# Loading the scale chunks of w_ada ahead of the shift chunks in an eight-core block kernel

**Trace summary.** One profiled execution on the slowest core, in us unless ns is written; L12 is line 12 of the kernel. 1 busy time (PEld: TensorE's weight loads), 2 busy tenths in 40 slices (PEclk: granted clock), 3 DMA queues, 4 the chain that ended last, 5 costly groups with the idle time before them and its releaser, 6 DMA issues.

```text
span 623.8 us, 10522 instructions; the slowest of 8 cores (614.1 to 623.8 us)
## 1 busy us (share of the span) xinstructions
PE 559.0 (90%) x3390; PEld 494.8 (79%) x3390; DVE 437.6 (70%) x581; ACT 327.9 (53%) x494; POOL 242.3 (39%) x167
## 2 busy tenths in 40 slices
PE   3689789999999999976877998998999997999993
PEld 0346668888878887755867998998999997999993
DVE  0566768788786878777899586566455689749762
ACT  2326746666666666554494741436566644433432
POOL 1005315554646556464580632286000346715000
PEclk9787978888888889989977998999999999999997
DMA  7994243424332433360423313352433565797501
GB/s 232 331 356 145 76 167 102 126 76 136 111 122 101 136 103 105 102 206 1 142 78 139 99 69 136 136 176 95 136 136 136 203 205 185 217 299 250 197 1 69
DMA packets 19686, 91.04 MB, mean 146 GB/s; under 512 B 3232, under 2 KB 3232, under 8 KB 12848
## 3 DMA queue, kind: packets, MB, share of 16 engines
q1 hardware_dynamic: 18768, 85.12, 40.8%
q0 software_dynamic: 576, 4.19, 2.1%
q10 hardware_dynamic: 288, 1.05, 0.6%
HBM read 89.30 MB, written 1.05 MB: 145 GB/s over the span
## 4 chain that ended last, share of the span: by engine, by line
PE 72%; DVE 11%; issue 5%; ACT 5%; DMA 5%; SPq 1%; DVEq 0%; ACTq 0%
PE ps L729 12%; PE ps L730 11%; PE ps L731 11%; PE ps L614 4%; PE ps L615 4%; PE ps L616 4%; PE ps L668 4%; DMA ada_w<-ada 4%; PE ps L669 4%; PE ps L670 4%; DVE w_lo L1353 3%; PE ps L604 2%; PE ps L583 1%; DVE m_sum L1498 1%; PE ps L829 1%
## 5 line engine op out<-in xcount | busy, mean ns | idle before, releaser
L1353 DVE TENSOR_TENSOR w_lo<-stage,w_hi 128x1024 fp32r<-128x1024 f32 x82 | 127.4, 1581 | 49.4 <-ACT w_hi L996 49.3
L996 ACT ACTIVATE w_hi<-stage 128x1024 fp32r<-128x1024 f32 x82 | 85.3, 1057 | 100.4 <-PE ps L731 90.7
L729 PE MATMUL ps<-h_own_hi,w_hi 128*128 128x256 f32 (+1 forms) x384 | 111.6, 291 | 8.0 <-DVE w_lo L1353 5.2
L1717 POOL TENSOR_TENSOR m_sum<-m_sum,m_part 128x512 f32<-128x512 f32 x63 | 84.2, 1345 | 75.0 <-ACT m_part L1005 74.6
L730 PE MATMUL ps<-h_own_lo,w_hi 128*128 128x256 f32 (+1 forms) x384 | 110.6, 288 | 0.0
L731 PE MATMUL ps<-h_own_hi,w_lo 128*128 128x256 f32 (+1 forms) x384 | 110.2, 287 | 0.0
L729 PEld LDWEIGHTS ps<-h_own_hi,w_hi 128*128 128x128 f32 x384 | 74.6, 194 | 9.0 <-issue 8.9
L731 PEld LDWEIGHTS ps<-h_own_hi,w_lo 128*128 128x128 f32 x384 | 74.6, 194 | 0.0
L730 PEld LDWEIGHTS ps<-h_own_lo,w_hi 128*128 128x128 f32 x384 | 74.2, 193 | 0.1
L1005 ACT ACTIVATE m_part<-ps,scale_bwd 128x512 f32<-128x512 f32 x56 | 38.1, 685 | 39.0 <-DVE m_sum L1366 35.5
L668 PE MATMUL ps<-kw_hi,xn_hi 128*128 128x512 f32 x112 | 48.9, 436 | 5.8 <-ACT m_part L1005 4.9
(11 more groups left out here) (261 smaller groups left out, 1444.3 us busy)
## 6 DMA issues: line engine op xcount, KB each, us to landing
stage<-chunks SPq DMA_DIRECT2D x41, 1024.0 KB, 5.5
xs<-xr SPq DMA_DIRECT2D x17, 512.0 KB, 5.9
ada_w<-ada SPq DMA_DIRECT2D x8, 1024.0 KB, 15.2
xt<-xt SPq DMA_DIRECT2D x16, 512.0 KB, 7.0
xr_s<-xr SPq DMA_DIRECT2D x13, 512.0 KB, 3.3
gate_w<-ada POOLq DMA_DIRECT2D x4, 1024.0 KB, 7.6
gk_in<-gk SPq DMA_DIRECT2D x9, 256.0 KB, 6.7
wk_in<-wk SPq DMA_DIRECT2D x4, 512.0 KB, 20.8
```

What stands on the lines that cost most here:

```text
L729: pe.matmul(bank, lhs[0], rhs[0], start=first, stop=False)
L996: act.activation(w_hi[n % 2][:, :, cols], stage[n % STAGES][:, :, cols], ACT.Copy).then_inc(chunk_hi, 1)
L1353: dve.tensor_tensor(w_lo[n % 2][:, :, cols], stage[n % STAGES][:, :, cols], w_hi[n % 2][:, :, cols].bitcast(F32), ALU.subtract).then_inc(c ...
L1717: pool.tensor_tensor(m_sum[1][:, c, :], m_sum[1][:, c, :], m_part[n % 2][:, :], ALU.add).then_inc(m_bwd_added, 1)
```

**Old kernel.**

- time, median of 3: 619.18 us (617.4 to 627.18)
- profiled execution: time / span: 625.38 us / 623.8 us
- cores' spans: 614.1 to 623.8 us
- granted clock of the cores: 0.909 to 0.962
- PE busy: 559.0 us (90%)
- DVE busy: 437.6 us (70%)
- ACT busy: 327.9 us (53%)
- POOL busy: 242.3 us (39%)
- HBM read / written: 89.30 / 1.05 MB
- chain of waits: PE, DVE, ACT, DMA: 72%, 11%, 5%, 5%

**Reference program.**

```python
ada = jax.nn.silu(c) @ w_ada[l] + b_ada[l]            # w_ada 1024 x 3072
shift, scale, gate = jnp.split(ada[:, None, :], 3, axis=-1)
h = rms_norm(x, g_pre[l]) * (1.0 + scale) + shift
proj = h @ w_in[l]
(p_in, p_gate, q, k, v, gla_gate, lr_f, lr_b, bg_pool, bg_gla) = jnp.split(proj, split_idx, axis=-1)
...
la_f = jax.nn.log_sigmoid(lr_f @ gk_up_fwd[l] + gk_bias_fwd[l]) / GLA_GATE_NORMALIZER
la_b = jax.nn.log_sigmoid(lr_b @ gk_up_bwd[l] + gk_bias_bwd[l]) / GLA_GATE_NORMALIZER
...
cum = jnp.cumsum(la, axis=2)
k_end = k * jnp.exp(cum[:, :, -1:] - cum)
chunk_kv = jnp.einsum('bnjhd,bnjhv->nbhdv', k_end, v)
```

**Patch.** The chunks of w_ada are stored scale 0 to 3, then shift 0 to 3, then gate. The loads come in the order: x rows and the scale chunks, the key weights, the low-rank weights, the shift chunks. Scale 0 and 1 are made by TensorE as rows, scale 2 and 3 and all of the shift by VectorE as sums. The keys of tiles 0 and 1 are multiplied ahead of the shift, and their shift row is added by a matmul of its own later. GpSimd takes over the scaling of the low-rank weights and one split. Rounds 0, 1 and 2 of the loop are written out on each engine in an order of their own. The statistics of tiles 2 and 3 come with one 1 MB load into a buffer of its own (`early`); tiles 0 and 1 have halves of the low-rank bank of their own, and tile 1 a gate-logit bank of its own (`z_bank`).

```diff
-            load_stats(0)
+            load_xr(0)
+            load_stats(1)
             load_ada(0)
             load_ada(1)
-            load_stats(1)
+            load_xt(0)
             load_ada(2)
-            load_xt(0)
             load_ada(3)
-            load_ada(4)
-            sp.dma_start(wlr_in[:, :, :], wlr_d).then_inc(wlr_loaded, 16)
-            load_ada(5)
             load_xt(1)
-            load_ada(6)
-            load_ada(7)
-            load_gk(0)
-            load_bias(0)
-            load_stats(2)
             load_wk(0)
             load_wk(1)
             load_wk(2)
             load_wk(3)
-            load_stats(3)
-            load_xr(0)
+            sp.dma_start(wlr_in[:, :, :], wlr_d).then_inc(wlr_loaded, 16)
+            load_gk(0)
+            load_bias(0)
+            load_ada(4)
+            load_ada(5)
+            load_ada(6)
+            load_ada(7)
+            load_early()
+            load_xt(2)
+            load_xt(3)
             load_stats(4)
-            for it in range(ROUNDS):
+            load_gk(1)
+            load_stats(5)
+            load_xr(1)
+            load_bias(1)
+            load_stats(6)
+            for it in range(2, ROUNDS):
...
+            def scale_part_row(n):
+                if n == 0:
+                    pe.wait_ge(c_ready, 1)
+                pe.wait_ge(ada_loaded[n], 16)
+                at = CHUNK * n
+                for k in range(KT):
+                    last = pe.matmul(ps[0:1, M_BANK[1], at:at + CHUNK], c_act[:, k:k + 1], ada_w[n][:, k, :],
+                                     start=(k == 0), stop=(k == KT - 1))
+                last.then_inc(ada_rowed, 1)
+
+            def turn_scale():
+                pe.wait_ge(row_copied, 1)
+                for k in range(2 * ROWED):
+                    last = pe.matmul(ps[:, M_BANK[0], k:k + 1], scale_row[0:1, P * k:P * k + P], one_col[0:1, :], start=True, stop=True)
+                last.then_inc(scale_turned, 1)
...
+            def ada_column(n):
+
+                i = n - ROWED
+                pe.wait_ge(ada_summed, i + 1)
                 for m in range(2):
                     for e in range(2):
-                        last = pe.matmul(ps[:, M_BANK[0], 2 * n + m:2 * n + m + 1], ada_acc[:, n, e, P * m:P * m + P],
+                        last = pe.matmul(ps[:, column_bank(n), 2 * n + m:2 * n + m + 1], ada_acc[:, i % 4, e, P * m:P * m + P],
                                          ones[:, 0:1], start=(e == 0), stop=(e == 1))
...
-            def key_shift(tiles):
-
-                for k in tiles:
-                    pe.wait_ge(wk_loaded[k // 2], 16)
+            def key_shift(j):
+
+                pe.wait_ge(wk_loaded[j], 16)
+                for k in (2 * j, 2 * j + 1):
                     last = pe.matmul(ps[:, M_BANK[1]], h_shift[:, k:k + 1].broadcast_to([P, P]), wk_in[:, k, :], start=(k == 0), stop=(k == KT - 1))
                 last.then_inc(k_shift_done, 1)
...
                 if t == 0:
-                    pe.wait_ge(wlr_ready, 2)
-                else:
+                    pe.wait_ge(wlr_ready, 1)
+                elif t >= 2:
                     pe.wait_ge(lr_ready, t)
-                halves = ps[:, R_BANK, 0:2 * P].rearrange("p (a b) -> p a b", a=2)
+                at = 2 * P * (t % 2)
...
+                if t >= 2:
+                    shift_keys(t)
+
+            def shift_keys(t):
                 if t == 0:
                     pe.wait_ge(k_shift_ready, 1)
                     pe.wait_ge(consts_made, 7)
-                pe.matmul(bank, two_rows[:, :], k_shift[:, :], start=False, stop=True).then_inc(k_done, 1)
+                pe.matmul(ps[:, K_BANK[t % 2]], two_rows[:, :], k_shift[:, :], start=False, stop=True).then_inc(k_done, 1)
...
-            shift_part_row(0)
+            scale_part_row(0)
             spread_rstd(0)
-            scale_column(0)
-            shift_part_row(1)
+            scale_part_row(1)
             spread_rstd(1)
-            scale_column(1)
-            shift_part_row(2)
-            shift_part_row(3)
-            turn_shift()
-            scale_column(2)
-            scale_column(3)
-            low_rank_shift()
-            key_shift(range(2))
+            turn_scale()
+            ada_column(2)
+            ada_column(3)
+            keys(0)
             low_rank(0)
-            key_shift(range(2, 4))
-            for it in range(ROUNDS):
+            keys(1)
+            low_rank(1)
+            for j in range(4):
+                ada_column(4 + j)
+            for j in range(4):
+                low_rank_shift(j)
+            key_shift(0)
+            gate_logits(0)
+            key_shift(1)
+            gate_logits(1)
+            spread_rstd(2)
+            key_shift(2)
+            key_shift(3)
+            suffix(0)
+            shift_keys(0)
+            shift_keys(1)
+            low_rank(2)
+            spread_rstd(3)
+            suffix(1)
+            keys(2)
+            gate_logits(2)
+            low_rank(3)
+            for n in m_behind(2):
+                far_product(n)
+            spread_rstd(4)
+            for it in range(3, ROUNDS):
...
+            sum_squares(0)
+            sum_squares(1)
+            act.wait_ge(ada_rowed, ROWED)
+            act.activation(scale_row[0:1, :], ps[0:1, M_BANK[1]], ACT.Copy).then_inc(row_copied, 1)
+            split_h(0)
+            act.wait_ge(scale_ready, 1)
+            split_wk(range(4))
+            split_h(1)
+            split_wk(range(4, KT))
+            act.wait_ge(wlr_multiplied, 1)
+            act.activation(wlr[:, :, :], wlr_scaled[:, :, :], ACT.Copy).then_inc(wlr_hi_ready, 1)
+            act.activation(wlr_own[:, :, :], wlr_in[:, :, :], ACT.Copy).then_inc(wlr_hi_ready, 1)
+            split_gk(0)
+            sum_squares(2)
             sum_squares(3)
+            act.wait_ge(lr_shift_done, 4)
+            act.activation(lr_shift[:, :], ps[:, M_BANK[2], 0:1], ACT.Copy).then_inc(lr_shift_ready, 1)
             act.wait_ge(lr_shift_ready, 1)
 
...
+            split_low_rank(0)
+            split_low_rank(1)
+            soft_abs(0)
+            soft_exp(0)
+            soft_log(0)
+            split_la(0)
+            split_acc(0)
+            soft_abs(1)
+            soft_exp(1)
+            soft_log(1)
+            act.wait_ge(k_shift_done, 4)
+            act.activation(k_shift[:, :], ps[:, M_BANK[1]], ACT.Copy).then_inc(k_shift_hi, 1)
+            decay(0)
+            split_h(2)
+            split_la(1)
+            split_kw(0)
+            split_xn(0)
+            split_gk(1)
+            sum_squares(4)
+            split_low_rank(2)
+            decay(1)
+            split_h(3)
+            split_kw(1)
+            sum_squares(5)
+            split_xn(1)
+            split_low_rank(3)
+            soft_abs(2)
+            soft_exp(2)
+            bwd_share(0)
+            soft_log(2)
+            bwd_share(1)
+            split_la(2)
+            split_acc(1)
+            sum_squares(6)
+
+            for it in range(3, ROUNDS):
...
             dve.wait_ge(c_ready, 1)
-            ada_sums(0)
             inverse_rms(0)
             diagonal(0)
-            ada_sums(1)
+            diagonal(1)
             norm_xt(0)
-            diagonal(1)
+            ada_sums(2)
             split_h(0)
-            ada_sums(2)
+            ada_sums(3)
             norm_xt(1)
-            split_h(1)
-            ada_sums(3)
-
-            dve.wait_ge(shift_turned, 1)
-            dve.tensor_tensor(h_shift[:, :], ps[:, S_BANK, 0:KT], vecs[:, V_SHIFT:V_SHIFT + KT], ALU.add).then_inc(shift_ready, 1)
-            dve.wait_ge(ada_columns, 4)
+            dve.wait_ge(scale_turned, 1)
+            dve.wait_ge(ada_columns, 4 - ROWED)
             dve.scalar_tensor_tensor(h_scale[:, :], ps[:, M_BANK[0], 0:KT], 1.0, vecs[:, V_SCALE:V_SCALE + KT],
                                      ALU.add, ALU.add).then_inc(mod_part, 1)
             dve.wait_ge(mod_part, 1)
             dve.tensor_tensor(h_scale[:, :], h_scale[:, :], vecs[:, V_GPRE:V_GPRE + KT], ALU.mult).then_inc(scale_ready, 1)
             dve.wait_ge(scale_ready, 1)
-            dve.tensor_tensor(wlr_scaled[:, :, :], wlr_in[:, :, :], h_scale[:, :].unsqueeze(2).broadcast_to([P, KT, P]),
-                              ALU.mult).then_inc(wlr_multiplied, 1)
-            dve.wait_ge(wlr_hi_ready, 1)
-            dve.tensor_tensor(wlr_own[:, :, 96:128], wlr_in[:, :, 0:32], wlr_own[:, :, 0:32].bitcast(F32), ALU.subtract).then_inc(wlr_ready, 1)
-            dve.wait_ge(wlr_hi_ready, 2)
-            dve.tensor_tensor(wlr[:, :, 96:128], wlr_scaled[:, :, 0:32], wlr[:, :, 0:32].bitcast(F32), ALU.subtract).then_inc(wlr_ready, 1)
+            split_wk(range(KT))
+            for n in range(4, 8):
+                ada_sums(n)
+            for j in range(4):
+                shift_columns(j)
             split_gk(0)
...
+            split_low_rank(0)
+            add_bias(0)
+            split_low_rank(1)
+            inverse_rms(1)
```

(119 more changed lines are left out.)

161 lines of the change are left out of this document (66 added, 95 removed).

**Estimate beforehand.** The prediction took the start-up, until TensorE is fed without gaps, as what the change acts on: 17 us earlier, 3 given back, so 14 less than 619, giving 605 us, between 598 and 614.

**Outcome.** Run time went up by 0.56%.

| | before | changed |
|---|---|---|
| time, median (us) | 620.1 (617.4 to 631.78, 22 runs) | 624.47 (621.72 to 649.8, 22 runs) |
| ratio, with 95% interval | | 1.0056 [1.003, 1.0082] |
| profiled execution, time / span (us) | 625.38 / 623.8 | 624.39 / 622.8 |
| its PE / DVE / ACT / POOL busy (us) | 559.0 / 437.6 / 327.9 / 242.3 | 553.3 / 443.2 / 326.4 / 247.9 |
| its chain of waits: PE, DVE, ACT, DMA | 72%, 11%, 5%, 5% | 68%, 14%, 6%, 3% |

The forecast was 605 us, between 598 and 614; the time is 624.5, half a per cent above the kernel before.

A forecast was written before the change was run, and what follows sets the result against it.

The forecast's parts named there:

- the scale be ready at 27 to 28 us: Start-up: about 6 MB instead of 12 ahead of h_scale, near 21 us, with sums and columns 27 to 28, before 45.79.
- the key weights split by 34: Start-up: key weights split by about 34 us, both key products run while the shift chunks land and are summed.
- the sums done by 46 and the low-rank split at 48.5: Start-up: shift chunks landed and summed by about 46 us, the low-rank split starts near 48.5 instead of 53.29.
- The suffix 9 us behind the split: Start-up: first suffix product follows the low-rank split by about 9 us instead of 15, near 57.5, VectorE's way being clear.
- The keys of tile 2 8.5 us behind that: After the first suffix product: 14.6 us less one key product of about 6, so near 66, 17 us earlier.
- Three us given back by the first iterations, as the far products wait for VectorE: First iterations: 3 of the 17 us lost, VectorE having both tiles' splits back to back while far products wait.
- What is saved is kept to the end, as TensorE is busy 30.00 of 30 us: From about 91 us TensorE is always busy at clock 0.81, so the start-up saving lasts to the far tiles' end.
- The way to slower: First three iterations: VectorE behind, only 5 us saved; dense stretch at 0.76 for some 300 us, near 634; slower 0.05.

The follow-up runs named there:

- the first group: Later clearing, short shift sums, GpSimd's four operations on VectorE with later clearing, and all three, run together beside the kernel before (median 619.02 us).
- the second: All three edits with half of each shift chunk loaded, and ScalarE's split moved ahead with later clearing, run together beside the kernel before (median 618.69 us).

**Why the prediction was wrong.**

The prediction took 14 us off: it let the scale be ready at 27 to 28 us, the key weights split by 34, the shift sums done by 46, the low-rank split at 48.5, the first suffix product 9 us behind, at 57.5, and the keys of tile 2 at 66.

**The main cause.** The change brings the scale and the first keys forward, but what the first suffix product waits for is the shift, and that is no earlier. In the profiled executions the first suffix product stands at 67.9 to 70.0 us on seven cores of the changed kernel, against 68.1 to 70.1 before, and cores at full clock end at 614.5 us against 615.0. With no gain there, two things that act on single cores or pairs decide the slowest of eight: its median span is 622.8 us, against 617.0 in other, quicker runs of the kernel before.

**The step that failed: the sums done by 46 and the low-rank split at 48.5.** The scale (29.39) came 1.4 us late; 6 MB at the rates the forecast took, 254 GB/s for 20 us and then 338, are 22.7 us and not 21. The first keys began at 31.43, but the key weights were split at 41.3 and not by 34. The low-rank split came at 57.0 to 59.1 on the same seven cores, 8.5 to 10.6 us late and 4 us later than in the kernel before. Three limits lie one behind another:
- VectorE. The second four key weight splits took 7.40 us beside GpSimd's operations, and 2.74 with those operations moved to VectorE. The Trainium skill, "SBUF — State Buffer", section "Who interferes with whom", says that a VectorE instruction with two SBUF inputs contends with GpSimd reading SBUF; the trace agrees (1.85 us each instead of 0.69). Then four chunk sums of 2.9 us can't start until 41.3 and end at 53.0. With GpSimd's operations on VectorE, six of the eight steps of each shift sum left out and the clearing one chunk later, the first suffix product came 2 to 3 us earlier only.
- The loads. In that kernel VectorE waited for the last shift chunk until 47.9 to 49.7, and the key weights (2 MB) lie ahead of it; the forecast had it summed by 46. With half of each shift chunk loaded besides, the low-rank split came only 0.7 us earlier.
- TensorE. In the changed kernel 24 one-column products in a first group and 8 in a second sum the shift chunks, and 16 apply the shift to the low-rank weights: the last 24 take 5.4 us after the last sum. With half of each chunk loaded and the sums ready at 43.7, it was still busy with the second tile's products, in its list ahead, until 47.8. The prediction allowed 2.5 us for this whole tail.

**The suffix 9 us behind the split:** 10.9 were measured. **The keys of tile 2 8.5 us behind that:** 9.8. So they came at 79.5, 3.5 us earlier than before and not 17. Each link was slightly long; the shift alone accounts for 10 of the 13.5 us missed.

**Three us given back by the first iterations, as the far products wait for VectorE:** near in size, by luck, but out of a gain of 5.4 and not of 17, and the engine named was not the one waited for. From the first far product to the third suffix product (tile 4) full-clock cores of the changed kernel need 40.4 to 42.2 us, of the one before 36.3 to 37.2. TensorE waits 2.7 us for `m_part`, which ScalarE makes, and 2.3 for `acc_lo`, which GpSimd makes behind a split on ScalarE. Behind the first of these waits five of the six full-clock cores also have about 3.4 us at the lower clock level, with products every 0.43 us instead of 0.23. With one split of ScalarE moved ahead (and the clearing later) the waits were 1.4 us and, now for VectorE, 1.8 to 2.3, no full-clock core fell to the lower level, and the same stretch took 38.5 to 39.3 us.

**What is saved is kept to the end, as TensorE is busy 30.00 of 30 us:** right for a core at full clock, wrong for the metric. The 30.00 had been read on one of the two slow cores; the six others had 28.3 to 28.5. With clearing later and the stall taken away, cutting the shift sums brought the first suffix product 2.0 us earlier, and full-clock cores ended at 611.6 instead of 613.6, the whole of it; the median time of that kernel was 620.99, ratio 1.0 [0.9965, 1.0036]. Its three runs with no pair at 0.81 took 614.3 to 617.0 us, the other five 620.4 to 621.3.

**The slowest of eight.** Two things raise it:
- *A collision in some cores.* GpSimd clears 128x4608 twice once VectorE has made a set number of sums. In the kernel before that was all four, in the changed one it is five of six. So the clearing starts beside the last chunk, and on one core of eight two VectorE steps of 0.61 us together took 4.37. In the changed kernel 19 of 96 full-clock cores ended over 618.5 us, in the one before 1 of 158, in five kernels with the clearing one chunk later 0 of 104. In 10 of 15 runs the slowest core was such a full-clock core, at 620 to 624, and the five runs with no pair at 0.81 took 621.7 to 623.9 us, where 19 such runs of the kernel before took 617.1 to 620.5. Shown is the delay of the two steps, and that no core over 618.5 was left in the kernels with the clearing later. That each of the 19 cores had the collision is not shown: the one in a trace reached its first suffix product at 73.4 us, 3.4 behind the last of the others, and ended at 617.4. The same section of the Trainium skill says that VectorE in its two-port mode and GpSimd lock each other out for a whole instruction; 4.37 and 5.67 against 0.61 agree, if the one-input steps run in that mode, which no run here shows.
- *Pairs of cores at a granted clock of 0.81.* In the changed kernel these cores end at 621.7 us in the median (617.8 to 623.9), and 12 of 60 pairs had it. Kernels run side by side are the fair comparison: in the first group it was 0 of 44 pairs in the kernel before and 16 of 56 in the four variants of the changed one, in the second 1 of 36 and 22 of 40. In the 22 runs of the kernel before that stood beside the changed kernel it may have been more often: ten of them took 623 us or more, and of the 19 runs that are known to have no such pair none took over 620.5. That these pairs set the time once the collision is gone is shown: the kernel with the split moved ahead, with no full-clock core over 613.7, took 624.14 in the median. Why these kernels fall into it more often is open. Across eight profiles (the eight kernels, every pair), 11 of 14 pairs whose two cores reached the first far product within 1.05 us of each other had the low clock, and 2 of the other 18. That is a correlation, with a limit chosen after the fact; holding one core of each pair back wasn't tried.

**The way to slower** named the clock, 0.76 instead of 0.81 for the whole kernel. The clock was the right suspect and the level wrong: 0.81 had been read off the profiled core, which belonged to the only slow pair; its six neighbours were at 0.91 or less from 80 to 100 us and at 1.00 from 100 us on, against 0.76 and 0.81. The variants of the changed kernel don't lower the level, they raise the number of pairs that have it.

**What to carry to other kernels.**

Before a load or a sum is moved forward, list for the consumer that starts the dense part every producer with its own chain, and sum each chain on each engine it passes, the narrow products behind the last sum included: here three chains were within 5 us of one another, and speeding up the first was worth 3 us. A semaphore count stands for a place in an order; when the order or the number of steps changes, look at what else hangs on that count. Where the metric is the slowest of several cores, read all cores before pricing anything: a delay of 4 us that hits one core in five, or a clock that drops in one pair in five, cancels a gain that every core has. A wait in the dense part can cost more than itself: read the granted clock behind it.

**What was unexpected of the hardware.**

- The granted clock of 0.81 came in pairs of cores (0 and 1, 2 and 3, 4 and 5, 6 and 7), never in one core alone. In the kernel before cores 6 and 7 had 0.81 in the far tiles, 30.00 of 30 us busy, while core 5 of the same die had 1.00 with 132 products of the same kind; in the changed kernel cores 2 and 3 had 0.81, and core 5 again 1.00:

```profile
100.00:130.00 30.00, 28.45 (x132) 23.00 (x131) 25.17 (x37) 21.01 (x35) 17.11 (x14) 1.00 0.39 123
```

```profile
100.00:130.00 30.00, 26.52 (x123) 21.27 (x122) 25.47 (x37) 20.79 (x36) 17.55 (x14) 1.00 0.39 124
```

  A pair pays about 8 us for it by the first own-tile product (299.3 to 299.9 against 291.0 to 293.2). The Trainium skill, "TensorE: Matmul & The Clock Gate", section "Seeing it yourself", tells of a limiter to 13/16 of the clock that takes a whole die once three of its cores run dense products. The level agrees (0.81); the extent doesn't, as all eight cores ran the same dense far tiles and in the kernel before the other pair of the die (cores 4 and 5) was at 1.00. The measurement decides.
- Two VectorE steps of 128x256 with one input, 0.61 us together, took 4.37 and 5.67 us beside a clearing of 8 us on GpSimd, while six two-input steps of the same size beside the same clearing kept their 2.46 (50.53 on core 3 of the changed kernel). The Trainium skill, "SBUF — State Buffer", section "Who interferes with whom", states that a two-input step contends with GpSimd's reads and not with an instruction that only writes; the trace agrees.
- 16 one-column products took 3.38 to 3.55 us, 0.21 to 0.22 each, while products of 512 columns followed one another by 0.24 us (35.19 to 35.43 on core 3 of the changed kernel).
